# Second MLP: sums of weight blocks made by adding transfers from GpSimd instead of by VectorE

**Trace summary.** The page is one execution under the profiler, slowest core; times in us unless marked ns, Lnnn a source line. Parts: engine busy times, 40 slices in busy tenths (PEclk is TensorE's granted clock), DMA queues, the critical chain, the costliest instruction groups (busy, mean ns, idle before and its releaser), DMA issues.

```text
span 1160.7 us, 16203 instructions
## 1 busy us (share of the span) xinstructions
PE 1142.1 (98%) x6050; PEld 929.4 (80%) x6052; DVE 785.5 (68%) x1150; ACT 504.0 (43%) x873; POOL 24.7 (2%) x23
## 2 busy tenths in 40 slices
PE   7999999999999999999999999999999999999997
PEld 6877776698888888888889887678988888888886
DVE  6786667778887786852689234857767657668735
ACT  7755444545234234324541112854545445445431
POOL 0000000000000000000000001600000000000000
PEclk9999999999999999999999999999999999999999
DMA  9412212228767676644325321025143234224302
GB/s 317 135 55 73 73 37 55 74 74 276 246 221 237 217 248 225 220 143 145 127 74 158 108 73 38 25 77 186 53 145 104 78 109 129 90 75 133 119 1 73
DMA packets 84943, 146.42 MB, mean 126 GB/s; under 512 B 7938, under 2 KB 26242, under 8 KB 84866
## 3 DMA queue, kind: packets, MB, share of 16 engines
q1 hardware_dynamic: 61426, 99.12, 26.4%
q10 hardware_dynamic: 23440, 46.28, 12.3%
HBM read 142.46 MB, written 2.13 MB: 125 GB/s over the span
## 4 chain that ended last, share of the span: by engine, by line
PE 89%; DVE 6%; ACT 3%; issue 2%; DMA 1%; ACTq 0%; DVEq 0%
PE gemm L1422 21%; PE gemm L1424 21%; PE gemm L1423 21%; PE gemm L2013 2%; PE gemm L2011 2%; PE gemm L2012 2%; PE aux L1670 2%; PE gemm L1710 1%; PE gemm L1711 1%; PE gemm L1712 1%; PE aux L1463 1%; PE gemm L1620 1%; PE aux L2011 1%; PE aux L2013 1%; PE aux L2012 1%
## 5 line engine op out<-in xcount | busy, mean ns | idle before, releaser
L1422 PE MATMUL gemm<-xt_hi,w_hi 128*128 128x512 f32 (+1 forms) x704 | 254.4, 361 | 0.3 <-DVE xt_lo L2094 0.3
L1424 PE MATMUL gemm<-xt_hi,w_lo 128*128 128x512 f32 (+1 forms) x704 | 253.6, 360 | 0.0
L1423 PE MATMUL gemm<-xt_lo,w_hi 128*128 128x512 f32 (+1 forms) x704 | 253.6, 360 | 0.0
L2104 DVE TENSOR_TENSOR w_lo<-w_raw,w_hi 128x1024 fp32r<-128x1024 f32 (+1 forms) x115 | 135.3, 1204 | 23.4 <-ACT w_hi L1057 17.4
L1422 PEld LDWEIGHTS gemm<-xt_hi,w_hi 128*128 128x128 f32 x704 | 132.7, 188 | 20.7 <-DVE xt_lo L2094 0.5
L1423 PEld LDWEIGHTS gemm<-xt_lo,w_hi 128*128 128x128 f32 x704 | 132.7, 189 | 20.0
L1424 PEld LDWEIGHTS gemm<-xt_hi,w_lo 128*128 128x128 f32 x704 | 132.7, 189 | 19.8
L1057 ACT ACTIVATE w_hi<-w_raw 128x1024 fp32r<-128x1024 f32 x64 | 64.9, 1053 | 108.6 <-DVE mod_acc L2463 63.9
L1422 PE MATMUL gemm<-w_hi,ht_hi 128*128 128x512 f32 x256 | 100.2, 391 | 0.0
L1424 PE MATMUL gemm<-w_hi,ht_lo 128*128 128x512 f32 x256 | 99.7, 389 | 0.0
L1423 PE MATMUL gemm<-w_lo,ht_hi 128*128 128x512 f32 x256 | 99.7, 389 | 0.0
(11 more groups left out here) (317 smaller groups left out, 2069.3 us busy)
## 6 DMA issues: line engine op xcount, KB each, us to landing
wm<-in_w_mod ACTq DMA_DIRECT2D x64, 512.0 KB, 4.7
w_raw<-in_w_up SPq DMA_DIRECT2D x32, 512.0 KB, 4.2
w_raw<-in_w_down SPq DMA_DIRECT2D x32, 512.0 KB, 5.8
w_raw<-in_w_in SPq DMA_DIRECT2D x31, 512.0 KB, 4.8
raw_u<-in_w_mlp_in SPq DMA_DIRECT2D x28, 512.0 KB, 3.9
w_raw<-in_w_out SPq DMA_DIRECT2D x16, 512.0 KB, 4.7
raw_y<-in_w_mlp_out SPq DMA_DIRECT2D x16, 512.0 KB, 4.3
w_raw<-in_w_mlp_out SPq DMA_DIRECT2D x10, 512.0 KB, 4.9
```

Of the source, the lines that this page charges most:

```text
L1422: pe.matmul(bank, lh, rh, start=(k == 0), stop=False)
L1423: pe.matmul(bank, lh, rl, start=False, stop=False)
L1424: mm = pe.matmul(bank, ll, rh, start=False, stop=(k == KT - 1))
L2104: dve.tensor_tensor(w_lo[slot(s)][:, ks, 0:width], raw[q][:, :, 0:width], w_hi[slot(s)][:, ks, 0:width].bitcast(F32), ALU.subtract).then_i ...
```

**Timings so far.**

| what | value |
|---|---|
| median of 3 runs | 1162.64 us (1162.61 to 1163.02) |
| profiled execution | 1162.5 us, span 1160.7 us |
| PE (TensorE matmul) busy | 1142.1 us, 98% of the span |
| DVE (VectorE) busy | 785.5 us, 68% |
| ACT (ScalarE) busy | 504.0 us, 43% |
| POOL (GpSimd) busy | 24.7 us, 2% |
| chain that ended last | PE 89%, DVE 6%, ACT 3% |

**Task.**

```python
def _sq_relu_mlp(h, w1, w2):
    return jnp.square(jax.nn.relu(h @ w1)) @ w2
...
        y_x = _sq_relu_mlp(_modulate(x, g_pre_mlp[l], sh2, sc2), w_mlp_in[l], w_mlp_out[l])
        x = x + gt2 * _rmsnorm(y_x, g_post_mlp[l])
```

**Patch.** The four sums leave VectorE. GpSimd issues transfers that read a weight block from HBM and add it to what stands in SBUF (`accum_op=ALU.add`): x = B11 + B12 for p5, y = B12 + B22 for p7, then x + B22 for p6 and x + B21 for p4. So that all are plain sums, signs are turned: the sums of the hidden values change between add and subtract, and so do four additions at the end. The plain load of B12 no longer waits for the sum t4. Blocks B22 and B21 are now read from HBM once more in each chunk, and B12 as well, since they are still loaded for their own products.

```diff
+X_SUMS = {"p5": 1, "p6": 2, "p4": 3}
...
             def load_b12(i):
                 for v in range(2):
                     if i:
-                        sp.wait_ge(w_summed, w_sum_n(i - 1, "t4", v))
                         sp.wait_ge(down_lo, down_n(i - 1, "p2", v))
                     sp.dma_start(raw_y[v][:], down_quarter(i, 0, 1, v)).then_inc(y_raw[v], 16)
...
+            def add_block(dst, summed, i, f, d, v):
+                pool.dma_start(dst, down_quarter(i, f, d, v), accum_op=ALU.add).then_inc(summed, 16)
+
+            for i in range(FAST):
+                for v in range(2):
+                    pool.wait_ge(down_lo, down_n(i, "p1", v))
+                    add_block(raw_x[v][:], x_summed[v], i, 0, 1, v)
+                for v in range(2):
+                    pool.wait_ge(y_raw[v], 16 * (2 * i + 1))
+                    add_block(raw_y[v][:], y_summed[v], i, 1, 1, v)
+                for v in range(2):
+                    pool.wait_ge(down_lo, down_n(i, "p5", v))
+                    add_block(raw_x[v][:], x_summed[v], i, 1, 1, v)
+                for v in range(2):
+                    pool.wait_ge(down_lo, down_n(i, "p6", v))
+                    add_block(raw_x[v][:], x_summed[v], i, 1, 0, v)
...
+                    elif p == "p7":
+                        act.wait_ge(y_summed[v], 16 * (i + 1))
                     else:
-                        act.wait_ge(w_summed, w_sum_n(i, {"p7": "t3", "p5": "t1", "p6": "t2", "p4": "t4"}[p], v))
+                        act.wait_ge(x_summed[v], 16 * (3 * i + X_SUMS[p]))
...
-            def w_sum(i, name, vs=range(2)):
-
-                for v in vs:
-                    x_, y_, z_ = raw_x[v][:], raw_y[v][:], raw_z[v][:]
-                    if name == "t1":
-                        dve.wait_ge(down_lo, down_n(i, "p1", v))
-                        dve.wait_ge(y_raw[v], 16 * (2 * i + 1))
-                        ins = dve.tensor_tensor(x_, y_, x_, ALU.subtract)
-                    elif name == "t3":
-                        dve.wait_ge(w_summed, w_sum_n(i, "t1", v))
-                        dve.wait_ge(z_raw[v], 16 * (i + 1))
-                        ins = dve.tensor_tensor(y_, z_, y_, ALU.subtract)
-                    elif name == "t2":
-                        dve.wait_ge(down_lo, down_n(i, "p5", v))
-                        ins = dve.tensor_tensor(x_, z_, x_, ALU.subtract)
-                    else:
-                        dve.wait_ge(down_lo, down_n(i, "p6", v))
-                        dve.wait_ge(y_raw[v], 16 * (2 * i + 2))
-                        ins = dve.tensor_tensor(x_, x_, y_, ALU.subtract)
-                    ins.then_inc(w_summed, 1)
```

More of the change, by code:

```diff
@@ L238 @@
 ADDED = ("p7", "p6", "p2", "p4", "p3")
-W_SUMS = ("t1", "t3", "t2", "t4")
 H_SUMS = ("s3", "s1a", "s1b", "s2", "s4")
@@ L261, in added_n @@
     return 2 * (len(ADDED) * i + ADDED.index(p)) + m + 1
-def w_sum_n(i, name, v=1):
-    return 2 * (len(W_SUMS) * i + W_SUMS.index(name)) + v + 1
+X_SUMS = {"p5": 1, "p6": 2, "p4": 3}
 def h_sum_n(i, name):
@@ L536, in build @@
         up_hi, up_lo, down_hi, down_lo = (sem(n) for n in ("up_hi", "up_lo", "down_hi", "down_lo"))
-        w_summed, h_summed, parts_hi, parts_lo = (sem(n) for n in ("w_summed", "h_summed", "parts_hi", "parts_lo"))
+        x_summed, y_summed = ([sem(f"{n}{v}") for v in range(2)] for n in ("x_summed", "y_summed"))
+        h_summed, parts_hi, parts_lo = (sem(n) for n in ("h_summed", "parts_hi", "parts_lo"))
         up_done, down_done, added, merged = (sem(n) for n in ("up_done", "down_done", "added", "merged"))
@@ L563, in part_of, with down_quarter @@
             return part_sum[:]
+        def down_quarter(i, f, d, v):
+            r0 = i * D + f * NC + v * UK * P
+            return t["w_mlp_out_2"][r0:r0 + UK * P, d * NC:(d + 1) * NC].rearrange("(k p) n -> p k n", p=P)
         def root1(m):
@@ L658, in up_half @@
                     sp.dma_start(raw_u[v][:], src[v, :, :, c0:c0 + 256]).then_inc(up_loaded[v], 16)
-            def down_quarter(i, f, d, v):
-                r0 = i * D + f * NC + v * UK * P
-                return t["w_mlp_out_2"][r0:r0 + UK * P, d * NC:(d + 1) * NC].rearrange("(k p) n -> p k n", p=P)
             def load_b11(i):
@@ L702, in plain_unit @@
                     sp.wait_ge(down_lo, down_n(FAST - 1, ("p2", "p3")[e // 2], e % 2))
-                    sp.wait_ge(w_summed, w_sum_n(FAST - 1, "t4"))
                 sp.dma_start(dst[e % 2][:], src).then_inc(loaded[e % 2], 16)
@@ L2785, in h_sum @@
                     dve.wait_ge(parts_lo, product_n(i, "p7") + 1)
-                    ins = dve.tensor_tensor(part_sum[:, 0:2, :], a21[:, 0:2, :], a22[:, 0:2, :], ALU.add)
+                    ins = dve.tensor_tensor(part_sum[:, 0:2, :], a21[:, 0:2, :], a22[:, 0:2, :], ALU.subtract)
                 elif name == "s1b":
                     dve.wait_ge(h2_made, 8 * i + 8)
-                    ins = dve.tensor_tensor(part_sum[:, 2:4, :], a21[:, 2:4, :], a22[:, 2:4, :], ALU.add)
+                    ins = dve.tensor_tensor(part_sum[:, 2:4, :], a21[:, 2:4, :], a22[:, 2:4, :], ALU.subtract)
                 elif name == "s2":
@@ L2794, in h_sum @@
                     dve.wait_ge(parts_lo, product_n(i, "p6") + 1)
-                    ins = dve.tensor_tensor(part_sum[:], a12, part_sum[:], ALU.subtract)
+                    ins = dve.tensor_tensor(part_sum[:], a12, part_sum[:], ALU.add)
                 ins.then_inc(h_summed, 1)
@@ L2829, in _ @@
             down_low(0, "p1")
-            w_sum(0, "t1")
             for i in range(NCH):
@@ L2837, in _ @@
                     h_sum(i - 1, "s2")
-                    w_sum(i - 1, "t4", [0])
                     part_low(i - 1, "p6")
-                    w_sum(i - 1, "t4", [1])
                     down_low(i - 1, "p2")
@@ L2860, in _ @@
                         down_low(i, "p1")
-                        w_sum(i, "t1")
-                    w_sum(i, "t3")
-                    if i:
                         add_product(i - 1, "p3")
@@ L2872, in _ @@
                     down_low(i, "p5")
-                    w_sum(i, "t2")
                     down_low(i, "p6")
@@ L2877, in _ @@
                 dve.wait_ge(added, added_n(FAST - 1, "p4"))
-                did(dve.tensor_tensor(last_rows[0], last_rows[1], last_rows[0], ALU.subtract), tail_step)
+                did(dve.tensor_tensor(last_rows[0], last_rows[1], last_rows[0], ALU.add), tail_step)
                 plain_low(0, 0)
                 plain_low(0, 1)
-                add_kept(last_rows[1], 2)
-                for half in last_rows:
-                    did(dve.tensor_tensor(half, half, sum6[:], ALU.add), tail_step)
+                for m in range(2):
+                    did(dve.tensor_tensor(last_rows[1][:, m, :], aux[2 + m][:], last_rows[1][:, m, :], ALU.subtract),
+                        tail_step)
+                did(dve.tensor_tensor(last_rows[0], last_rows[0], sum6[:], ALU.add), tail_step)
+                did(dve.tensor_tensor(last_rows[1], last_rows[1], sum6[:], ALU.subtract), tail_step)
                 up_low(i, 3)
@@ L2892, in _ @@
                 h_low(3)
-                did(dve.tensor_tensor(first_rows[1], first_rows[1], sum6[:], ALU.add), merged)
+                did(dve.tensor_tensor(first_rows[1], first_rows[1], sum6[:], ALU.subtract), merged)
                 for c in range(4, 8):
```

**Estimate beforehand.** TensorE was taken to bound the second MLP, so relieving VectorE returns almost nothing and added waits cost time: 1162.6 + 2 x 4.5 (ahead of p1) + 3 x 1.5 (p6) = 1176 us, range 1162 to 1200 us.

**After the run.** Slower: a run takes 1.7% more time than it did.

The changed kernel takes 1183.07 us (1180.83 to 1185.09, 4 runs) against 1162.76 us for the kernel before (1162.61 to 1163.02, 4 runs). The ratio is 1.0174 with a 95% interval of 1.0155 to 1.0193: 20.3 us slower. The profiled execution took 1182.61 us with a span of 1180.7 us.

A forecast was written before the change was run, and what follows sets the result against it.

The forecast's parts named there:

- taking sums off VectorE: Second MLP: removing twelve pairs of VectorE sums, some 28 us, returns almost nothing, as none lies on the path setting the end.
- the four transfers in a row: Ahead of p1, adds to x then y: 2 MB in roughly 8 us, landing 3 to 6 us late in chunks 1 and 2.
- about twice a plain one: Adding transfers of 512 KB: may take about twice a plain load's 4.3 us to land, an estimate.
- strongest way to the other side: Adding transfers land as fast as plain ones, four within 8 us; time stays at 1162.5 us; chance within 0.2%: 0.22.
- the place ahead of p1: ScalarE wants y for p7 before rounding p1's hidden values; TensorE's wait counted as 2 x 4.5 us, chunks 1 and 2.
- 3 us more room: Chunk 0, four adds to x and y: about 3 us more room than chunks 1 and 2, no cost counted.
- The sum for p6: Two adding transfers behind p5's low part need 6 to 9 us, costing 0 to 3 us per chunk, counted 3 x 1.5.

The follow-up runs named there:

- both edits: Changed kernel with y's adds issued ahead of x's by GpSimd and the sum for p6 back on VectorE: 1162.91 us, ratio 1.0001 to the kernel before.

**Why the prediction was right, and what it sized too small.**

**What bounds the stage.** The prediction said that TensorE is full in the second MLP, so that taking sums off VectorE returns almost nothing. That is what the runs show: with the adds to y issued first and the sum for p6 given back to VectorE, so that no new wait reached TensorE, the kernel took 1162.91 us against 1162.87 us before, with 20 us less of work on VectorE.

**The main cause.** The 20.3 us come from TensorE standing still, and running at the lower clock for a while after its longer stops, because adding transfers land too late for ScalarE's program order. Most of it is one place: ahead of p1 in every chunk, where ScalarE waits for the sum for p7 in y and rounds p1's hidden values only behind it. Issuing the two adds to y ahead of the two to x, and changing nothing else, brought the time from 1183.07 to 1166.79 us. The prediction named this place, the four transfers in a row, and that TensorE would stand still for 3 to 6 us in chunks 1 and 2; in the trace it was idle for 3.7 and 4.1 us there.

**Why the transfers are late: they add.** The prediction estimated that a transfer that also reads SBUF takes about twice a plain one. With the same transfers as plain copies, the additions left out, the kernel took 1163.06 us, as before the change. Adding, the queue's 12.58 MB took 6.2% of 16 DMA engines over 1180.7 us, copying 3.4% over 1161.2 us: 73.2 against 39.5 us, a factor of 1.85. In landing time the factor is smaller: 6.0 against 4.0 us for those to x, 10.6 against 6.9 us for the two to y behind them. The Trainium skill, in "Collectives: The Full Stack", section "The bandwidth ceiling: the fold count and why AG ≠ RS ≠ AR", says of ring collectives that an add needs two source reads, with a measured ratio of 1.93 between those without and with it; the 1.85 here, for transfers into SBUF of one core, is near it. No run here separates a second read from the larger number of packets and from GpSimd's longer issue. The prediction's strongest way to the other side was that adds land as fast as plain loads and the time stays at 1162.5 us. The run with copies bears out that price; the condition didn't hold.

**The term that was too small.** The prediction had 4.5 us for the place ahead of p1 in two chunks, 9 us in all, and nothing for chunk 0. Measured, it cost 4.7, 5.6 and 5.9 us, together 16.1. Two things are in the 7 us of difference. Chunk 0 was left out, having 3 us more room than the others. It had that room, but the four transfers also took longer there: from GpSimd's first issue to the last landing 15.4 us, against 13.7 us in chunk 1, with two plain loads of 512 KB, issued at 840.96 us, running beside them. Besides, the kernel before had no slack at this place in chunk 0: TensorE already stood still for 0.5 us there. It was now idle for 3.5 us. And each of the three stops was followed by matmuls at half clock, 0.43 us apart instead of 0.23, some 1.6 us each time, 4.9 us in all: the prediction counted idle time alone. The idle time itself, 3.7 and 4.1 us in chunks 1 and 2, lay within the 3 to 6 us forecast. The sum for p6, whose adds come too late for ScalarE as well, was sized about right, 4.5 us predicted and 3.6 read from the trace; with that sum alone back on VectorE the kernel took 1180.71 us, 2.4 us less. With 16.1 in the place of 9, and 3.6 in the place of 4.5, the sum is 1162.6 + 16.1 + 3.6 = 1182.3 us, against 1183.1 measured. That the time fell inside the range of 1162 to 1200 us says little by itself, since the range is wide; what the runs bear out is the place and the wait.

**What to carry to other kernels.**

Before work is moved from a compute engine to a transfer, ask who waits for it and what stands behind that waiter in program order: here an engine with a quarter of its time free was relieved, and the full one paid. An adding transfer took nearly twice the DMA time of a copy of the same size, so it belongs where there is room between its issue and the use of the sum. Here the pairs that TensorE had to wait for were issued about 4 to 9 us before ScalarE was ready for them, and the pairs that cost nothing 15 us or more before. Its issue belongs at the moment its operands stand, not behind others that become ready later; with y's adds issued so, 16 of the 20 us were gone. When a stop of TensorE is priced, slower matmuls behind it can be part of the price: stops of 3.5 to 4.1 us cost some 1.6 us more here, stops of about 1 us did not.

**What the runs showed of the hardware.**

- An add needed 272 packets of 1.9 KB on average for 512 KB, a copy 144 packets of 3.6 KB (6528 and 3456 packets for 24 transfers, 12.58 MB). GpSimd was busy for 1.20 us with an add issued by itself and for 0.72 us with a copy.
- TensorE's granted clock fell to 0.50 (1.2 GHz) after stops of 3.5 to 4.1 us and stayed at 1.00 after those of about 1 us. The Trainium skill, in "TensorE: Matmul & The Clock Gate", section "What's actually happening", names 1.2 GHz as the idle level; the trace agrees on the level, with 0.50 granted from 942 to 944 us, but shows it only once matmuls ran again: from 938 to 940 us, with TensorE idle, the granted clock reads 1.00.
- The changed kernel's runs spread over 4.3 us (1180.83 to 1185.09) where those of the kernel before spread over 0.4 us. As plain copies they spread over 2.0 us, with both edits over 1.0 us, with the sum for p6 alone given back over 1.6 us, and with the adds to y first over 0.5 us. When the late transfers land may be the reason, but the copies spread without a new stop of TensorE, and it was not tested by itself.
